# Dilated attention: numerators and softmax sums of a head from one whole-array matmul

**Trace summary.** One profiled execution on the slowest core, in us unless ns is written; L12 is line 12 of the kernel. 1 busy time (PEld: TensorE's weight loads), 2 busy tenths in 40 slices (PEclk: granted clock), 3 DMA queues, 4 the chain that ended last, 5 costly groups with the idle time before them and its releaser, 6 DMA issues.

```text
span 2746.5 us, 41741 instructions; the slowest of 8 cores (2737.1 to 2746.5 us)
## 1 busy us (share of the span) xinstructions
PE 2501.5 (91%) x14337; PEld 1100.9 (40%) x14600; DVE 1577.9 (57%) x1774; ACT 1361.3 (50%) x1787; POOL 257.8 (9%) x390
## 2 busy tenths in 40 slices
PE   5999989998999989999978989989899898998997
PEld 2444434444333333333334434434344343443443
DVE  6666555556999977999934434353343433434442
ACT  2455447777887867888743323323233232332311
POOL 1000011100000000100101102011020111201120
PEclk9999999999999999999979999999999999999999
DMA  9745354557990002200142233152331423423141
GB/s 195 198 124 154 100 132 91 100 120 159 109 114 21 5 8 39 77 24 12 47 150 91 94 100 109 38 163 83 107 117 52 149 69 115 124 67 116 55 153 54
DMA packets 148025, 263.35 MB, mean 96 GB/s; under 512 B 60128, under 2 KB 101088, under 8 KB 145248
## 3 DMA queue, kind: packets, MB, share of 16 engines
q0 software_dynamic: 37552, 120.09, 19.3%
q1 hardware_dynamic: 110272, 140.59, 18.6%
HBM read 240.18 MB, written 65.54 MB: 111 GB/s over the span
## 4 chain that ended last, share of the span: by engine, by line
PE 74%; DVE 10%; issue 6%; DMA 5%; ACT 4%; DVEq 0%; ACTq 0%; another core or an unknown queue 0%; SPq 0%; POOL 0%; POOLq 0%
PE psum L934 11%; PE psum L911 9%; PE psum L919 9%; PE psum L597 7%; PE psum L729 6%; PE psum L704 5%; DVE arena L1447 5%; PE psum L823 4%; PE psum L709 3%; DMA arena<-x 3%; PE psum L622 3%; PE psum L648 2%; PE psum L885 2%; PE psum L593 2%; PE psum L841 2%
## 5 line engine op out<-in xcount | busy, mean ns | idle before, releaser
L1447 DVE TENSOR_TENSOR arena<-arena 128x2048 f32<-128x2048 f32 x240 | 555.1, 2313 | 41.7 <-ACT arena L1106 19.6
L1106 ACT ACTIVATE arena<-psum 128x1024 bf16<-128x1024 f32 x512 | 496.4, 1022 | 116.5 <-PE psum L709 106.7
L1204 ACT ACTIVATE arena<-psum 128x512 f32<-128x512 f32 x176 | 104.9, 596 | 492.1 <-PE psum L911 491.9
L911 PE MATMUL psum<-arena 128*128 128x512 bf16 x1382 | 330.5, 380 | 6.7 <-DMA arena<-wu_bf 3.3
L919 PE MATMUL psum<-arena 128*128 128x512 bf16 x1363 | 332.8, 384 | 2.4
L934 PE MATMUL psum<-arena 128*128 128x512 bf16 x1365 | 312.0, 379 | 13.1 <-DVE arena L1514 11.2
L1544 DVE SCALAR_TENSOR_TENSOR arena<-arena,psum 128x512 f32<-128x512 f32 x176 | 120.8, 687 | 288.9 <-ACT arena L1204 287.8
L704 PE MATMUL psum<-arena 128*128 128x512 bf16 x993 | 261.6, 379 | 15.1 <-ACT arena L1106 11.0
L729 PE MATMUL psum<-arena 128*128 128x512 bf16 x993 | 261.0, 381 | 14.6 <-ACT arena L1064 10.1
L1127 ACT ACTIVATE arena<-arena 128x1024 bf16<-128x1024 f32 x96 | 101.0, 1052 | 285.4 <-DVE arena L1527 131.1
L597 PE MATMUL psum<-arena 128*128 128x512 bf16 x937 | 217.9, 386 | 15.2 <-DVE arena L1282 7.7
(11 more groups left out here) (146 smaller groups left out, 2796.8 us busy)
## 6 DMA issues: line engine op xcount, KB each, us to landing
arena<-wg_bf POOLq DMA_DIRECT2D x176, 256.0 KB, 3.1
arena<-wu_bf POOLq DMA_DIRECT2D x176, 256.0 KB, 3.3
arena<-x SPq DMA_DIRECT2D x64, 512.0 KB, 9.5
out<-arena SPq DMA_DIRECT2D x32, 512.0 KB, 6.8
lat_d<-arena SPq DMA_DIRECT2D x8, 1024.0 KB, 7.7
wg_bf<-w_gate POOLq DMA_DIRECT2D x1, 5632.0 KB, 57.4
wu_bf<-w_up POOLq DMA_DIRECT2D x1, 5632.0 KB, 109.0
wd_bf<-w_down POOLq DMA_DIRECT2D x1, 5632.0 KB, 160.5
```

The source lines that it names most:

```text
L911: ins = e.matmul(out=ps[j % 2], lhsT=wgu[J % 3][:, 0, c, :], rhs=hgF[:, c, :], start=(c == 0), stop=(c == 7))
L1106: e.activation(out=PT5[G % 3][:, kt % 2, :], in_=psum[:, SLOT_OF[q, kt] % 3 * 1024:SLOT_OF[q, kt] % 3 * 1024 + 1024], func=AF.Exp, scale=S ...
L1447: e.tensor_tensor(out=accD, in0=accD, in1=PT5[G % 3].rearrange("p a b -> p (a b)"), op=ALU.add).then_inc(sem("ad"), 1)
```

**Timings so far.**

| quantity | value |
|---|---|
| median of 3 runs | 2746.04 us |
| profiled execution, its time | 2747.88 us |
| its span on the slowest core | 2746.5 us |
| TensorE busy | 2501.5 us (91%) |
| VectorE busy | 1577.9 us (57%) |
| ScalarE busy | 1361.3 us (50%) |
| chain that ended last | PE 74%, DVE 10%, issue 6%, DMA 5%, ACT 4% |
| of it, products of values (L648) | 2% |

**Task.**

```python
A_HEADS = 8
A_HEAD_DIM = 64
DILATED_BRANCHES = ((128, 1), (512, 4), (2048, 16))
def dilated_attention(q, k, v, positions):
    ...
        for window, dil in DILATED_BRANCHES:
            ...
            s = jnp.einsum('bqhd,bqkhd->bhqk', qb, kg).astype(jnp.float32) * scale
            s = s - slopes[None, :, None, None] * dist[:, None]
            s = jnp.where(valid[None, None], s, -jnp.inf)
            lse = jax.nn.logsumexp(s, axis=-1)
            p = jnp.exp(s - lse[..., None]).astype(v.dtype)
            outs.append(jnp.einsum('bhqk,bqkhd->bqhd', p, vg))
            lses.append(lse)
        alpha = jax.nn.softmax(jnp.stack(lses), axis=0)
        ...
        o = jnp.sum(alpha * jnp.stack(outs).astype(jnp.float32), axis=0)
```

**Change tried.** The values of a pair go to DRAM and to the buffers as 192 columns, those of one head, 64 ones, those of the other. A step is then two matmuls of 128 weight columns: columns 0 to 127 give numerators of the first head in partitions 0 to 63 and its sums in 64 to 127 of one bank, columns 64 to 191 give sums and then numerators of the second head in another bank. The three value buffers become two, taken in turn, so that a load waits for the branch two before it. The logarithm and the final product are issued once for each head, over 64 partitions. The staging copies write with gaps, and the ones in the staging tiles are set once at the start.

```diff
-    v_d = nc.dram_tensor("v_d", [S, 512], BF16).ap()
+    v_d = nc.dram_tensor("v_d", [S, 768], BF16).ap()
...
-    Vt = {2: view(122624, [128, 32, 128], BF16), 1: view(130816, [128, 32, 128], BF16), 0: view(139008, [128, 32, 128], BF16)}
+    Vt = [view(122624 + i * 12288, [128, 32, 192], BF16) for i in range(2)]
...
+    def taken_to(kind, b, i):
+        if kind == "v":
+            return vst[b % 2][:, 4 * i:4 * i + 4, :].rearrange("p a (t c) -> p a t c", t=3)[:, :, 0:3:2, :]
+        return {"q": qst, "k": kst}[kind][b % 2][:, i, :]
...
-        def load_v(p, o):
+        def load_v(p, o, js=slice(0, 32)):
             n, L = 3 * p + o, DORDER[o]
-            if n >= 3:
-                e.wait_ge(sem("bank"), 8 * (n - 2))
+            if n >= 2:
+                e.wait_ge(sem("bank"), 8 * (n - 1))
             A = (16, 4, 1)[L]
-            src = v_d[:, p * 128:(p + 1) * 128].rearrange("(a j i) c -> a i j c", a=A, j=32)
+            src = v_d[:, p * 192:(p + 1) * 192].rearrange("(a j i) c -> a i j c", a=A, j=32)
             for a in range(A):
                 w = 128 // A
-                e.dma_start(out=Vt[L][a * w:(a + 1) * w, :, :], in_=src[a]).then_inc(sem("V%d" % L), 16)
+                e.dma_start(out=Vt[n % 2][a * w:(a + 1) * w, js, :], in_=src[a][:, js, :]).then_inc(sem("V%d" % L if js.stop == 32 else "Vfirst"), 16)
...
                 for hh in range(2):
-                    e.matmul(out=ps[4 + 2 * (N % 2)][hh * 64:hh * 64 + 64, bcol:bcol + n], lhsT=Vt[L][:, j, hh * 64:hh * 64 + 64],
-                             rhs=P_[:, hh, col:col + n], start=first, stop=last, skip_group_check=True)
-                for hh in range(2):
-                    ins = e.matmul(out=ps[5 + 2 * (N % 2)][hh * 64:hh * 64 + 64, bcol:bcol + n], lhsT=ones[:, 0:64],
+                    ins = e.matmul(out=ps[4 + 2 * (N % 2) + hh][:, bcol:bcol + n], lhsT=Vt[(3 * p + o) % 2][:, j, hh * 64:hh * 64 + 128],
                                    rhs=P_[:, hh, col:col + n], start=first, stop=last, skip_group_check=True)
...
-            e.activation(out=recA, in_=acc[p % 2][:, 1, c * 1024:(c + 1) * 1024], func=AF.Ln).then_inc(sem("ln"), 1)
+            for hh in range(2):
+                sums = slice(64 - hh * 64, 128 - hh * 64)
+                ins = e.activation(out=recA[hh * 64:hh * 64 + 64, :], in_=acc[p % 2][sums, hh, c * 1024:(c + 1) * 1024], func=AF.Ln)
+            ins.then_inc(sem("ln"), 1)
...
-            e.tensor_tensor(out=oast[c], in0=acc[p % 2][:, 0, c * 1024:(c + 1) * 1024], in1=recA,
-                            op=ALU.mult).then_inc(sem("on"), 1)
+            for hh in range(2):
+                rows = slice(hh * 64, hh * 64 + 64)
+                ins = e.tensor_tensor(out=oast[c][rows, :], in0=acc[p % 2][rows, hh, c * 1024:(c + 1) * 1024], in1=recA[rows, :], op=ALU.mult)
+            ins.then_inc(sem("on"), 1)
```

More of the change, by code:

```diff
@@ L157, in build @@
     cs_d = nc.dram_tensor("cs_d", [2, 64, S], F32).ap()
-    NB = 207 * 1024
+    NB = 212736
     arena = nc.alloc_sbuf_tensor("arena", [128, NB], U8)
@@ L209, in build @@
     kst = [view(S1 + 4096 + i * 8192, [128, 4, 512], BF16) for i in range(2)]
-    vst = [view(S1 + 16384 + i * 4096, [128, 4, 512], BF16) for i in range(2)]
-    lst = [view(S1 + 24576 + i * 8192, [128, 8, 512], BF16) for i in range(2)]
+    vst = [view(S1 + 16384 + i * 6144, [128, 16, 192], BF16) for i in range(2)]
+    lst = [view(S1 + 28672 + i * 8192, [128, 8, 512], BF16) for i in range(2)]
     posi = view(8192 + 24576, [128, S], I32)
@@ L214, in build @@
     angp, angi = view(8192, [128, 1024], I32), view(8192 + 4096, [128, 1024], I32)
[L215 to L219, removed]
+    cs = view(S1 + 45056, [128, 2, 512], F32)
+    sqs = [view(S1 + 49152 + i * 1024, [128, 512], BF16) for i in range(2)]
+    rstd1 = view(S1 + 51200, [128, 512], F32)
+    TA_ = view(S1 + 53248, [128, 512], F32)
+    TB_ = view(S1 + 55296, [128, 512], F32)
     acc = [view(51968, [128, 2, S], F32), view(155392, [128, 2, S], F32)]
@@ L283, in build, with as_taken @@
     COL0 = {"q": 0, "k": 512, "v": 1024, "cq": 1536, "ckv": 1920, "kr": 2176}
+    def taken_to(kind, b, i):
+        if kind == "v":
+            return vst[b % 2][:, 4 * i:4 * i + 4, :].rearrange("p a (t c) -> p a t c", t=3)[:, :, 0:3:2, :]
+        return {"q": qst, "k": kst}[kind][b % 2][:, i, :]
+    def as_taken(kind, bank):
+        return bank.rearrange("p (a t c) -> p a t c", a=4, t=2) if kind == "v" else bank
     def taken(R):
@@ L387, in sync @@
             e.wait_ge(sem("tD"), 6 * b + 6)
-            e.dma_start(out=v_d[b * 512:(b + 1) * 512, :].rearrange("(t p) c -> p t c", p=128), in_=vst[i]).then_inc(sem("vst%d" % i), 16)
+            e.dma_start(out=v_d[b * 512:(b + 1) * 512, :].rearrange("(t p) c -> p t c", p=128), in_=vst[i].rearrange("p (t a) c -> p t (a c)", t=4)).then_inc(sem("vst%d" % i), 16)
             if b == 7:
@@ L392, in sync @@
                 e.wait_ge(sem("pj"), 7 * NTILE)
-                load_v(0, 0)
+                load_v(0, 0, slice(0, 21))
             e.wait_ge(sem("lat"), 5 * b + 5)
@@ L408, in sync @@
         e.wait_ge(sem("pj"), 8 * NTILE)
+        load_v(0, 0, slice(21, 32))
+        e.wait_ge(sem("dabs"), len(DISTS))
         load_v(0, 1)
-        e.wait_ge(sem("dabs"), len(DISTS))
-        load_v(0, 2)
         e.wait_ge(sem("rope"), 24)
@@ L421, in sync @@
                     e.dma_start(out=ckvnT[:, :, bs], in_=lat_d[:, 3:5, bs]).then_inc(sem("lat%d" % b), 16)
+            load_v(p, 2)
             if p >= 1:
                 store_oa(p - 1, 0)
+                store_oa(p - 1, 1)
             if p < 3:
@@ L426, in sync @@
             if p >= 1:
-                store_oa(p - 1, 1)
                 store_oa(p - 1, 2)
+                store_oa(p - 1, 3)
             if p < 3:
                 load_v(p + 1, 1)
[L431 to L434, removed]
             if p < 2:
@@ L634, in products @@
             e.wait_ge(sem("P"), G + 1)
-            if g == 0:
+            if g == 0 and p == 0 and o == 0:
+                e.wait_ge(sem("Vfirst"), 16)
+            elif g == 0 or (p == 0 and o == 0 and g == 10):
                 e.wait_ge(sem("V%d" % L), 16 * (16, 4, 1)[L] * (p + 1))
@@ L1002, in scalar @@
                     e.wait_ge(sem("pj"), R + 1)
-                    e.copy(out={"q": qst, "k": kst, "v": vst}[kind][b % 2][:, i, :], in_=bank).then_inc(sem("tA"), 1)
+                    e.copy(out=taken_to(kind, b, i), in_=as_taken(kind, bank)).then_inc(sem("tA"), 1)
                 if kind in ("cq", "ckv"):
@@ L1298, in vector @@
         c0(e.memset(ones, 1.0))
+        for i in range(2):
+            e.memset(vst[i][:, :, 64:128], 1.0)
         for t in range(4):
@@ L1315, in vector @@
                         e.wait_ge(sem("%sst%d" % (kind, b % 2)), 16 * (b // 2))
-                    e.tensor_copy(out={"q": qst, "k": kst, "v": vst}[kind][b % 2][:, i, :], in_=ps[2 + R % 4]).then_inc(sem("tD"), 1)
+                    e.tensor_copy(out=taken_to(kind, b, i), in_=as_taken(kind, ps[2 + R % 4])).then_inc(sem("tD"), 1)
                 for n in late:
```

**After the run.** Change in run time: +1.6%.

The changed kernel took 2788.25 us in its profiled execution and 2790.68 us in another, against 2744.26 to 2746.04 us of the kernel before: a ratio of 1.0162 with an interval of 1.0133 to 1.0192. It is slower by 1.6%. (In part of all executions the cores of one die show a lower granted clock and take longer; the ratios, spans and times here leave those out.) The predicted range, 2720 to 2758 us, doesn't hold it; the change stays within 2%, but on the other side from the 2740 us forecast.

A forecast was written before the change was run, and what follows sets the result against it. TensorE was taken to bound dilated attention. 2746 - 19 (shape changes) + 10 (logarithms) + 2 (last pair) + 1 (value loads) = 2740 us, range 2720 to 2758 us with eight chances in ten.

The forecast's parts named there:

- The half-array matmuls already run in pairs: Products in dilated attention: four half-array matmuls stream as long as two whole-array; only a shape change goes, saving 19 us.
- A merge falls on an engine with room: Final product on VectorE, 1.22 us, issued twice per merge at the same length: taken as free, no time added.
- A doubled logarithm costs 0.8 us at 12 places: On ScalarE between exponentials: another 1.05 us at 12 places makes products wait about 0.8 us each, 10 us.
- The four of the last pair: Doubled logarithms of the last pair, falling among evictions after the dilated attention products: 1 us or 2 added.
- Value loads with one branch of lead: Loads carrying half as many bytes again, one branch of lead in place of two: 1 us of waits.
- The way to a slower time that the forecast named: Value loads miss their branch, products stand some 3 us in eight branches, doubled logarithms cost full length: 2764 us.

**Why the prediction was wrong.**

The main cause: each logarithm and each merge became two instructions of full length on half the partitions, and they hand one buffer of reciprocals to and fro between ScalarE and VectorE. ScalarE spent 2.1 us in each logarithm, and at nine of twelve places first stood 0.5 to 2.1 us for the last merge (12.4 us in all on core 0), with the exponentials behind them in its program; TensorE ran out of exponentials at twelve places, and after nine of these stops its granted clock fell to 0.50, the 1.2 GHz level. The kernel before with nothing but this doubling took 2799.55 us, its stage of dilated attention (first to last product) 303.3 us against 265.6; the changed kernel with both single again lost the whole penalty, its stage 254.5 us against 296.5, and ran at a ratio of 0.9958 to the kernel before.

The forecast was 6 us faster: 19 saved, 13 lost. The stages measured 11.1 us saved by the products, 42.0 lost in the stage to the doubling, 10.6 in the up-projection behind it and 3.9 in the wait between the two, some 45 us slower. That it stayed within 2%, to which the prediction gave 0.94, is not to its credit: the direction was wrong.

- **The half-array matmuls already run in pairs, so halving them saves no streaming, only a change of shape: right in kind, about 8 us too large.** The forecast was 0.10 us in each of 192 groups, 19 us. That 0.10 us is seen at single places (0.50 us from products to bias before, 0.40 after), but the stage without the doubling gained 11.1 us. The branches of a pair that have no logarithm fell from 22.9 to 21.8 us, 0.07 a group. Most of the rest turned into waits for exponentials, 11 to 12 us in place of 5.5. The Trainium skill (TensorEngine Tiling (Array Packing), Key Properties) says that a switch of tiling mode drains TensorE. The 0.10 us that went with one such switch agrees.
- **A merge falls on an engine with room: the step that failed.** VectorE was 57% busy, and that was the wrong thing to look at. The next logarithm may not write the reciprocals before the last merge has read them, so a merge of 2.44 us stands on ScalarE's path, and through the exponentials on TensorE's. Logarithms waited 12.4 us for merges where they had waited 1.2. Part of that wait is the merge's place and not its length: in one stop the reciprocal was done 6.4 us before the merge began, which stood in VectorE's program behind a bank that TensorE hadn't filled. Issuing the merge ahead of that bank wasn't tried. Doubled merges alone cost 16.5 us of the stage, against nothing in the forecast; a second buffer of reciprocals took the stage from 296.5 to 277.1 us.
- **A doubled logarithm costs 0.8 us at 12 places, 10 us: less than half of what it cost.** Doubled logarithms alone cost 22.7 us of the stage. The stops were 1.7 to 2.3 us where those of the kernel with neither doubled were about 1.1 or less. Products waited 25.5 us for exponentials on the slowest core where they waited 11 to 12 with neither doubled, some 13 us more; the remaining 9 are put down to the clock, 0.91 and 0.94 in two stretches of 60 us where it had been 1.00.
- **The clock was left out of the sum altogether.** On core 0 the changed kernel's stage is 41.9 us longer than with the doubling undone (296.3 and 254.4). Products waited 22.5 us longer for exponentials (34.7 and 12.2). That leaves 19.4 us, and the granted clock can account for it: over the nine stretches of 24 us from 410 to 626 us it was 0.96, 0.82, 0.86, 1.00, 0.88, 0.76, 1.00, 0.93 and 0.73, which is 25 us of full clock not granted, about 4 of them in the stops themselves. That is a sum and not a run: none kept the stops and held the clock up. The clock fell in the same way with half-array products in the kernel before once the doubling was in, so the wider products aren't what lowers it.
- **The four of the last pair cost 1 or 2 us: wrong.** They lie among the evictions of the up-projection (the matmuls behind the stage), on both engines that empty its banks, and it went from 30.3 to 40.9 us; 41.3 with the doubling alone in the kernel before. On core 0 its matmuls wait 11.0 us for the two engines (3.5 before), and its clock is 0.92 (1.00 before).
- **Value loads with one branch of lead cost about 1 us: right for the changed kernel, and hidden by its own slowness.** Its cores waited 0 to 2.5 us for values. With the doubling undone the branches are shorter, and waits of up to 17.2 us came out, that much on one core and 0 to 7.7 on the others. The way to a slower time that the forecast named, late value loads, was therefore not the one that came; but it is next in line where branches get shorter.
- **Open:** between the stage and the up-projection the changed kernel waits 4.2 us (median; 0.3 before) for a weight. On core 0 the last value load was issued at 608 to 627 us in place of 558 to 570, the latents behind it from 631 us in place of 593, and the weight itself from 636 us in place of 600; it took 24.0 us to land in place of 17.8. That the loads before it delay it was read from these times only and not tried.

**What to carry to other kernels.**

Before calling work on a half-idle engine free, follow who may not start until it ends: a buffer that two engines hand to and fro puts both their times on one path, whatever their busy shares say. An operation over half the partitions took as long as one over all of them (logarithm 1.05 us, merge 1.22 us), so a layout that puts a head's sums and numerators on different halves doubled both here (the reciprocal between them stayed single). Price a stop of TensorE with the clock that follows it, from rows in which both are seen: here 22.5 us of stops came with about 19 us more.

**What the runs showed that was not expected.**

The clock's fall is not tied to one length of stop. In the changed kernel a stop of 1.79 us at 428.95 was followed by a granted clock of 0.57 from 432 to 436, while stops of the same 1.79 us at 506.35 and 584.57 were followed by 1.00. And in the kernel with two buffers of reciprocals, with stops of 1.71 to 1.79 us for exponentials at the same twelve places, one core kept a clock of 1.00 from 550 to 610 us and another 0.91; their stages are 271.6 and 283.8 us, and values came 1.5 and 7.4 us late.
